# Loading the next sequence's first weights and x during the feed-forward, in a hybrid attention and DeltaNet block on 8 cores

## The chip, the cores and the metric

One Trainium2 chip, all 8 cores. Each core runs the same program on 2 of the 16 sequences, with no exchange between cores. The metric is the device time in microseconds of the slowest core. A trace holds one execution; its times run from the first instruction of a core. GpSimd is POOL in the rows, VectorE DVE, ScalarE ACT, TensorE PE, SyncE SP.

## The reference

For each sequence (2048 tokens, width 1024), cut to what matters here:

```
h    = rmsnorm(x, norm1_g)
proj = h @ w_in                      # NSA q, k, v and gates; DeltaNet q, k, v, z, b, a
q, k = partial_rope(...)             # sine and cosine of positions * inverse frequency
o_nsa = rmsnorm(gates . (compressed + selected + window attention))
o_gdn = gated delta rule over silu(causal_conv(qkv)), normed, gated by silu(z)
x    = x + concat(o_nsa, o_gdn) @ w_out
h    = rmsnorm(x, norm2_g)
x    = x + (silu(h @ w_gate) * (h @ w_up)) @ w_down
out  = rmsnorm(x, final_g)
```

## The kernel before

The program is written engine by engine, with semaphores set by hand. Each core does its two sequences one after the other, and each sequence in five stages with a barrier between them: `proj` (norm, transposes and the attention's projections, 16 tiles of 128 tokens), `gproj` (the DeltaNet's projection and convolution), `mix` (attention and DeltaNet), `out` (output projection, residual, second norm) and `ffn` (feed-forward, final norm, store). A barrier makes an engine wait until the others have finished their instructions of the stage; SP's stores of the results must also have landed (`out_st`).

How `proj` starts, by engine:

- SP issues its loads in the order of its program. For sequence 0: x tile 0, `cbf` (128x3104 bf16: masks, identity), `ropec`, `g1T` (these three are `first_in`, `sp_consts_first`), then in `sp_norm` the positions `posi`, x tiles 1 and 2, `esel`, nine further constants (`sp_consts`, `const_in`), then x tiles 3 to 15. Tile i goes to buffer i % 3 and waits for the `nhn` of tile i-3.
- VectorE waits for `first_in` and `posi`. `dve_norm` then computes the angles of the rotary embedding in a chain of eleven instructions: a cast of 128x16, two products, then on tiles of 512 elements casts, subtractions (two tensors in SBUF) and comparisons (TENSOR_SCALAR). The chain ends in `nang`. Later, for each tile, `dve_normed` scales x to `nhn` (TENSOR_SCALAR, f32 to bf16, SBUF to SBUF), and `dve_transposed` copies the transposed tile from PSUM to `hT`. The order is nhn 0, nhn 1, hT 0, hT 1, nhn 2 and so on.
- ScalarE (`act_norm`) first waits for GpSimd's memset of `Vtok` and for the chain, takes the sine, and then for each tile the sum of squares, a logarithm and an exponential (`nstat`), which `nhn` needs.
- GpSimd waits for `first_in`, issues in `pool_load_proj` the loads of weights, which are cast from f32 to bf16 on the way (`wqk` in two loads, `wtm`, `w1`, `w2`, `posT`, four tiles `gwb`), and then clears buffers in `pool_proj`; the last two of these are rows 64 to 96 of `QK`, eight planes (32x16384) and two planes (32x4096).
- TensorE (`pe_norm`, `pe_proj`) transposes `nhn`, then multiplies `hT` by `wqk` and `wtm`.

The stage `ffn` runs twice over the 22 weight blocks (`wgu`, loaded by GpSimd in `pool_ffn`) and 8 tiles of down-projection from `actT` and `wd`; SP loads x2 and stores the results in `sp_ffn`.

Two lines of the order matter most:

```
pool_program:  first_in.wait_ge(e, "all"); for s: pool_load_proj(e, s); pool_proj(e, s); barrier(...)
sp_program:    sp_load_x(e, 0, 0); sp_consts_first(e); for s: sp_norm(e, s); barrier(...) ...
```

Of the kernel before, what the change touches and what calls it, by code (L numbers as in the profile page):

```python
# [10 lines left out]
I32 = mybir.dt.int32  # L11
# [144 lines left out]
def build_program(tables, learning):  # L156
# [129 lines left out]
    XB0 = al.at
    xbuf = [al(f"xbuf{i}", [128, 515], F32) for i in range(2)]
    AC0 = al.at
    acc = [al(f"acc{i}", [128, 512], F32) for i in range(2)]
    vtmp = [al(f"vtmp{i}", [128, 512], BF16) for i in range(2)]  # L290
    sqb = [al(f"sqb{i}", [128, 512], BF16) for i in range(2)]

    n_xt = [al(f"n_xt{i}", [128, D], F32) for i in range(3)]
    al = Arena(XB0, "n")
    n_junk = al("junk", [128, D], BF16)
    n_stat = al("stat", [128, NT, 2], F32)
    posi = al("posi", [128, NT], I32)
    posf = al("posf", [128, NT], F32)
    assert al.at <= AC0
    al = Arena(AC0, "n")  # L300
    n_hn = [al(f"hn{i}", [128, D], BF16) for i in range(2)]
    angi = al("angi", [128, 2, NT, 16], I32)
    ang = al("ang", [128, 2, NT, 16], F32)

    al = Arena(B0)
# [43 lines left out]
    al = Arena(Q0 + 4 * T * 2, "f")  # L350
    wd = al("wd", [128, NFC, D], BF16)
    wgu = [al(f"wgu{i}", [128, 1024], BF16) for i in range(6)]
    al = Arena(al.at, "o")
    o_hn = [al(f"hn{i}", [128, D], BF16) for i in range(2)]
    o_junk = al("junk", [128, D], BF16)
    o_stat = al("stat", [128, NT, 2], F32)
    assert al.at <= V0
    al = Arena(V0, "f")
    actT = al("actT", [128, NFC, 1024], BF16)
    sgt = [al(f"sgt{i}", [128, 512], BF16) for i in range(2)]  # L360
    f_x2t = [al(f"x2t{i}", [128, D], F32) for i in range(2)]
# [61 lines left out]

    def sp_consts_first(e):
        for out, in_ in ((cbf[:], cbf_d[:]), (ropec[:], ropec_d[:]), (g1T[:], g1_d[:])):
            e.dma_start(out=out, in_=in_).then_inc(*first_in.up("all", 16))

    def sp_consts(e):
        for out, in_ in ((selc[:].rearrange("p a b -> p (a b)"), selc_d[:]), (nsag[:], nsag_d[:]), (cf32[:], cf32_d[:]),  # L430
                         (convw[:].rearrange("p a b -> p (a b)"), convw_d[:]), (gng[:], gng_d[:]), (g2T[:], g2_d[:]),
                         (fgb[:], fg_d[0:1, :].to_broadcast([128, D])), (dtb[:], gdnc_d[0:1, 4:8].to_broadcast([128, 4])),
                         (negA[:], gdnc_d[0:1, 0:4].to_broadcast([128, 4]))):
            e.dma_start(out=out, in_=in_).then_inc(*const_in.up("all", 16))
# [25 lines left out]

    def sp_norm(e, s):
        e.dma_start(out=posi[:], in_=pos_d[s]).then_inc(*pos_in.up(s, 16))
        for i in range(1 if s == 0 else 0, NT):
            if i == 3:
                for g in range(2):
                    e.dma_start(out=QK[64:96, 8 + g, :], in_=esel_d[:]).then_inc(*esel_in.up(s, 16))
                if s == 0:
                    sp_consts(e)
            sp_load_x(e, s, i)
# [58 lines left out]

    def pool_load_proj(e, s):
        for side in range(2):
            e.dma_start(out=wqk[:, side].rearrange("p k n -> p (k n)"), in_=wqk_d[side]).then_inc(*wqk_in.up(s, 16))
        e.dma_start(out=wtm[:].rearrange("p k n -> p (k n)"), in_=wtm_d[:]).then_inc(*wtm_in.up(s, 16))
        e.dma_start(out=w1[:].rearrange("p a l h -> p (a l h)"), in_=w1_d[:]).then_inc(*cw_in.up(s, 16))
        e.dma_start(out=w2[:], in_=w2_d[:]).then_inc(*cw_in.up(s, 16))
        if s == 0:
            e.dma_start(out=posT[:].rearrange("p a l -> p (a l)"), in_=posT_d[:]).then_inc(*cw_in.up(s, 16))
        for w in range(4):
            pool_load_gwb(e, s, w)  # L540

    GSEQ = []
# [28 lines left out]
    def pe_proj(e, s):  # L572
# [8 lines left out]
            t.then_inc(*p_pe.up(("T", s, i)))  # L581

        pe_norm(e, s, 0)
        esel_in.wait_ge(e, s)
        for i in range(NT):
            tsl = slice(i * 128, (i + 1) * 128)
            if i + 1 < NT:
# [941 lines left out]
    def pool_ffn(e, s):  # L1529
        for u in range(3, 2 * NFC):  # L1530
            pool_load_wgu(e, s, u)
            if u < NFC:
                e.dma_start(out=wd[:, u, :], in_=wd_d[:, u * D:(u + 1) * D]).then_inc(*wd_in.up(s, 16))
            if u < 6:
                e.dma_start(out=wd[:, u - 3, :], in_=wd_d[:, (u - 3) * D:(u - 2) * D]).then_inc(*wd_in.up(s, 16))

    def pe_ffn(e, s):
        nf = 0
        for th in range(2):
            for fc in range(NFC):  # L1540
# [12 lines left out]
            wd_in.wait_ge(e, s)
            for tl in range(8):
                i = th * 8 + tl
                if tl % 4 == 0:
                    f_dve.wait_ge(e, ("act", s, 2 * (th * NFC + NFC - 1) + tl // 4))
                for half in range(2):
                    if i:
                        f_dve.wait_ge(e, ("add", s, i - 1, half))  # L1560
                    for fc in range(NFC):
                        m_ = mm(e, ps[6 + half][:], actT[:, fc, tl * 128:(tl + 1) * 128], wd[:, fc, half * 512:(half + 1) * 512], fc == 0, fc == NFC - 1)
                    m_.then_inc(*f_pe.up(("down", s, i, half)))

    def act_ffn(e, s):
# [21 lines left out]
    def dve_ffn(e, s):  # L1587
        for th in range(2):
            for fc in range(NFC):
                u = th * NFC + fc  # L1590
                for tb in range(2):
                    n = 2 * u + tb
                    f_pe.wait_ge(e, ("up", s, u, tb))
                    f_act.wait_ge(e, ("silu", s, n))
                    if th and fc == 0:
                        f_pe.wait_ge(e, ("down", s, 7, 1))
                    tt(e, actT[:, fc, tb * 512:(tb + 1) * 512], ps[(2 * n + 1) % 6][:], sgt[n % 2][:], ALU.mult).then_inc(*f_dve.up(("act", s, n)))
            for tl in range(8):
                i = th * 8 + tl
                b = i % 2  # L1600
                fx2_in[b].wait_ge(e, (s, i))
                if i >= 2:
                    out_st[b].wait_ge(e, (s, i - 2))
                for half in range(2):
                    hs = slice(half * 512, (half + 1) * 512)
                    f_pe.wait_ge(e, ("down", s, i, half))
                    tt(e, f_x3t[b][:, hs], ps[6 + half][:], f_x2t[b][:, hs], ALU.add).then_inc(*f_dve.up(("add", s, i, half)))
                f_act.wait_ge(e, ("rstd", s, i))
                f_dve.wait_ge(e)
                stt(e, f_x3t[b][:], f_x3t[b][:], f_stat[:, 1:2], fgb[:], ALU.mult, ALU.mult).then_inc(*f_dve.up(("fin", s, i)))  # L1610

    def sp_ffn(e, s):
# [3 lines left out]
        for i in range(NT):  # L1616
# [50 lines left out]
            barrier(e, "dve", ("ffn", s))  # L1667

    def pool_program(e):
        first_in.wait_ge(e, "all")  # L1670
        for s in range(NSEQ):
            pool_load_proj(e, s)
            pool_proj(e, s)
            barrier(e, "pool", ("proj", s))
            pool_gproj(e, s)
            barrier(e, "pool", ("gproj", s))
# [144 lines left out]
```

## Time and profile before

| | |
|---|---|
| median of 3 runs | 2732.42 us (2730.81 to 2734.15) |
| the profiled execution | 2735.57 us |
| its span, slowest core (6) | 2734.0 us |
| spans of the eight cores | 2714.2 to 2734.0 us |
| TensorE busy, share of the span | 2279.0 us, 83% |
| VectorE, ScalarE, GpSimd | 54%, 48%, 23% |
| DMA traffic | 167.51 MB, mean 61 GB/s |

A row of a timeline says: start, duration, engine, line, operation, what is written and read, form, how many; in brackets the idle time ahead and what ended it. Rows that follow one another on an engine and are alike are merged, so "x2" with 15.15 is the stretch from the start of the first to the end of the second. A DMA's row on an engine is only its issue; the time from issue to landing stands in the list of DMA issues. Packets are the pieces that the DMA engines move; q0 is GpSimd's queue, q1 SP's.

### The profile page before, as it was taken

Reading aid. Unit: us, or ns where it says so; the run is one execution under the profiler, and the core shown is the slowest. Engines: PE = TensorE matmul, PEld = TensorE weight load, DVE = VectorE, ACT = ScalarE, POOL = GpSimd, SP = SyncE. Lnnn points to the kernel's source line nnn. Section 1 sums busy time; section 2 is a strip of 40 time slices with the busy share of each in tenths; the row PEclk is TensorE's granted clock in tenths of the full one; section 3 lists DMA queues with packets and bytes.
Section 4 is the critical chain, followed back from the end, with each engine's and each line's share of the span. In section 5 each row is a group of like instructions: output and inputs, shape, how many; then the busy total and the mean of one; then the engine's idle time right before and its main releaser. Section 6 shows DMA issues by size and latency. Waiting matters only on the chain.

```text
span 2734.0 us, 52871 instructions; the slowest of 8 cores (2714.2 to 2734.0 us)
## 1 busy us (share of the span) xinstructions
PE 2279.0 (83%) x17536; PEld 1300.8 (48%) x17716; DVE 1466.9 (54%) x2825; ACT 1316.3 (48%) x2751; POOL 628.5 (23%) x879
## 2 busy tenths in 40 slices
PE   4988667777878999999959885677778699999997
PEld 2544346565654444444435444455556444444443
DVE  5758777768665312221266786777676562222122
ACT  3868456677863211211146774577778531112111
POOL 3011133444430121010030112244345302200100
PEclk9989888999988999999978998899999799999999
DMA  7111000000008664442371110000000086744422
GB/s 168 58 20 28 1 5 6 6 6 10 6 6 239 127 115 93 113 77 47 100 168 40 24 24 2 5 6 6 9 6 6 8 266 118 116 99 98 75 52 93
DMA packets 65688, 167.51 MB, mean 61 GB/s; under 512 B 8976, under 2 KB 9104, under 8 KB 64656
## 3 DMA queue, kind: packets, MB, share of 16 engines
q0 software_dynamic: 40176, 77.85, 17.8%
q1 hardware_dynamic: 25248, 86.27, 9.4%
q8 instruction: 150, 2.46, 0.4%
q14 instruction: 114, 0.93, 0.1%
HBM read 208.37 MB, written 33.55 MB: 88 GB/s over the span
## 4 chain that ended last, share of the span: by engine, by line
PE 59%; DVE 18%; issue 10%; ACT 6%; POOL 3%; DMA 2%; DVEq 1%; ACTq 0%; POOLq 0%; SPq 0%
PE ps L399 57%; DVE s_gacc L413 4%; DVE s_gM L405 1%; DMA s_oxt<-x 1%; DVE s_sm L405 1%; ACT s_PT L402 1%; DVE s_Sst L405 1%; DVE s_gSbf L405 1%; ACT s_gacc L402 1%; DVEq L59 1%; ACT s_gxbuf L402 1%; DVE s_impsum L405 1%; DMA s_gn_xt<-x 1%; ACT s_gq L402 1%; POOL s_gEA L405 1%
## 5 line engine op out<-in xcount | busy, mean ns | idle before, releaser
L402 ACT ACTIVATE s_PT<-ps 128x512 bf16<-128x512 f32 (+3 forms) x1152 | 519.0, 502 | 215.0 <-PE ps L399 207.5
L399 PE MATMUL ps<-s_hT,s_fwgu 128*128 128x512 bf16 x2760 | 609.7, 381 | 7.2 <-DVE s_hT L405 4.2
L399 PEld LDWEIGHTS ps<-s_hT,s_fwgu 128*128 128x128 bf16 x2816 | 276.4, 98 | 339.6 <-issue 10.1
L399 PE MATMUL ps<-s_QK 96*128 96x512 bf16 (+3 forms) x1088 | 364.4, 347 | 27.3 <-ACT s_PT L402 25.5
L405 DVE TENSOR_TENSOR s_factT<-ps,s_fsgt 128x512 bf16<-128x512 f32 x176 | 121.8, 692 | 486.9 <-PE ps L399 479.5
L402 ACT ACTIVATE s_fsgt<-ps 128x512 bf16<-128x512 f32 x176 | 105.1, 597 | 485.3 <-PE ps L399 485.3
L399 PE MATMUL ps<-s_Vtok,s_PT 128*128 128x65 bf16 x3296 | 284.4, 198 | 24.7 <-DVE s_onsa L405 13.7
L399 PE MATMUL ps<-s_fwd,s_factT 128*128 128x512 bf16 x1380 | 303.1, 379 | 1.5
L399 PEld LDWEIGHTS ps<-s_Vtok,s_PT 128*128 128x128 bf16 x3296 | 218.9, 101 | 123.9 <-issue 51.0
L413 DVE SCALAR_TENSOR_TENSOR s_gacc<-s_gxbuf,s_convw,s_gacc 128x512 f32<-128x512 f32 x288 | 214.0, 750 | 55.0 <-ACT s_gacc L402 27.4
L399 PE MATMUL ps<-s_hT,s_gwb 128*128 128x512 bf16 x996 | 234.6, 383 | 8.6 <-DVE s_nbeta L409 6.8
L1439 POOL DMA_DIRECT2D s_fwgu<-wg x88 | 47.0, 534 | 762.1 <-PE ps L399 757.8
L399 PEld LDWEIGHTS ps<-s_fwd,s_factT 128*128 128x128 bf16 x1408 | 137.8, 98 | 166.1
L405 POOL TENSOR_TENSOR s_onsa<-s_onsa,s_tmpo 128x256 f32<-128x256 f32 x128 | 92.5, 723 | 436.7 <-DVE s_tmpo L405 436.7
L399 PE MATMUL ps<-s_cbf 128*128 128x128 bf16 (+1 forms) x736 | 172.4, 236 | 0.0
L402 ACT ACTIVATE s_fjunk<-s_fx3t 128x1024 bf16<-128x1024 f32 x32 | 33.8, 1056 | 254.7 <-DVE s_fx3t L405 254.7
L399 PEld LDWEIGHTS ps<-s_hT,s_gwb 128*128 128x128 bf16 x1024 | 94.9, 98 | 108.7 <-issue 11.5
L399 PEld LDWEIGHTS ps<-s_QK 96*128 96x128 bf16 x1088 | 110.1, 101 | 50.5 <-issue 39.4
L405 DVE TENSOR_TENSOR s_fx3t<-ps,s_fx2t 128x512 f32<-128x512 f32 x64 | 44.2, 691 | 157.8 <-PE ps L399 157.8
L399 PE MATMUL ps<-s_wqk,s_hT 128*128 128x512 bf16 x492 | 119.1, 393 | 1.3 <-issue 0.2
L405 DVE TENSOR_TENSOR s_gM<-ps,s_gM 128x512 bf16<-128x512 f32 x160 | 109.9, 687 | 14.8 <-PE ps L399 11.0
L402 ACT ACTIVATE s_gX<-ps 128x512 bf16<-128x512 f32 x160 | 95.9, 599 | 31.5 <-PE ps L399 30.4
(219 smaller groups left out, 3680.5 us busy)
## 6 DMA issues: line engine op xcount, KB each, us to landing
s_fwgu<-wg POOLq DMA_DIRECT2D x88, 256.0 KB, 4.7
s_fwgu<-wu POOLq DMA_DIRECT2D x88, 256.0 KB, 5.4
s_gn_xt<-x SPq DMA_DIRECT2D x32, 512.0 KB, 4.2
s_oxt<-x SPq DMA_DIRECT2D x32, 512.0 KB, 9.2
x2s<-s_ox2t SPq DMA_DIRECT2D x32, 512.0 KB, 6.7
s_fx2t<-x2s SPq DMA_DIRECT2D x32, 512.0 KB, 4.2
out<-s_fx3t SPq DMA_DIRECT2D x32, 512.0 KB, 2.9
s_fwd<-wd POOLq DMA_DIRECT2D x44, 256.0 KB, 6.7
```

The lines of the kernel that those rows point to most:

```text
L59: e.wait_ge(self.sem, v)
L399: return e.matmul(out, lhsT, rhs, start=start, stop=stop, skip_group_check=skip)
L402: return e.activation(out=out, in_=in_, func=func, **kw)
L405: return e.tensor_tensor(out=out, in0=in0, in1=in1, op=op)
L413: return e.scalar_tensor_tensor(out=out, in0=in0, scalar=scalar, in1=in1, op0=op0, op1=op1)
L1439: e.dma_start(out=wgu[rg][:], in_=wg_d[u % NFC]).then_inc(*wgu_in[rg].up((s, u), 16))
```

## The change

1. `pool_load_proj` is split. `pool_load_first` (`wqk`, `wtm`) is issued by GpSimd ahead of the wait for `first_in` in sequence 0, and for sequence 1 at the end of `pool_ffn` of sequence 0, with the four `gwb` behind it. The rest (`w1`, `w2`, `posT`, in sequence 0 also `gwb`) is issued behind the memsets of `pool_proj` and a wait for the fourth `nhn`.
2. SP loads only the first 1056 columns of `cbf` in `first_in`; the rest is the first of the ten constants, and `esel` and the constants come between x tiles 7 and 8 instead of before tile 3. TensorE waits for `esel` at the end of `proj`. x tiles 0 and 1 of sequence 1 are loaded in `sp_ffn`, ahead of the last store.
3. The memory is laid out so that these buffers lie beside those of the feed-forward; `actT` is in two pieces.

```diff
-    wqk = al("wqk", [128, 2, 8, 512], BF16)
-    wtm = al("wtm", [128, 8, NTM], BF16)
...
+    actT_a = Arena(Q0, "f")("actTa", [128, 8, 1024], BF16)
+    al = Arena(F0, "f")
+    actT_b = al("actTb", [128, NFC - 8, 1024], BF16)
...
+    al = Arena(al.at, "p")
+    n_xt = [al(f"xt{i}", [128, D], F32) for i in range(2)] + [n_xt2]
+    wqk = al("wqk", [128, 2, 8, 512], BF16)
+    wtm = al("wtm", [128, 8, NTM], BF16)
+    gwb = [al(f"wb{i}", [128, 1024], BF16) for i in range(4)]
...
     def sp_consts_first(e):
-        for out, in_ in ((cbf[:], cbf_d[:]), (ropec[:], ropec_d[:]), (g1T[:], g1_d[:])):
+        for out, in_ in ((cbf[:, 0:1056], cbf_d[:, 0:1056]), (ropec[:], ropec_d[:]), (g1T[:], g1_d[:])):
...
     def sp_norm(e, s):
         e.dma_start(out=posi[:], in_=pos_d[s]).then_inc(*pos_in.up(s, 16))
-        for i in range(1 if s == 0 else 0, NT):
-            if i == 3:
+        for i in range(2 if s else 1, NT):
+            if i == 8:
...
-    def pool_load_proj(e, s):
+    def pool_load_first(e, s):
         for side in range(2):
             e.dma_start(out=wqk[:, side].rearrange("p k n -> p (k n)"), in_=wqk_d[side]).then_inc(*wqk_in.up(s, 16))
         e.dma_start(out=wtm[:].rearrange("p k n -> p (k n)"), in_=wtm_d[:]).then_inc(*wtm_in.up(s, 16))
+
+    def pool_load_proj(e, s):
         e.dma_start(out=w1[:].rearrange("p a l h -> p (a l h)"), in_=w1_d[:]).then_inc(*cw_in.up(s, 16))
...
-        for w in range(4):
-            pool_load_gwb(e, s, w)
...
+        if s + 1 < NSEQ:
+            pool_load_first(e, s + 1)
+            for w in range(4):
+                pool_load_gwb(e, s + 1, w)
...
+        if s + 1 < NSEQ:
+            sp_load_x(e, s + 1, 0)
+            sp_load_x(e, s + 1, 1)
         store(NT - 1)
...
     def pool_program(e):
-        first_in.wait_ge(e, "all")
         for s in range(NSEQ):
+            if s == 0:
+                pool_load_first(e, s)
+            first_in.wait_ge(e, "all")
+            pool_proj(e, s)
+            n_dve.wait_ge(e, ("hn", s, 3))
             pool_load_proj(e, s)
-            pool_proj(e, s)
+            if s == 0:
+                for w in range(4):
+                    pool_load_gwb(e, s, w)
```

GpSimd at the start of the program, before:

```order
L533 DMA s_wqk<-wqk 128x4096 [waits first_in]
L533 DMA s_wqk<-wqk 128x4096
L534 DMA s_wtm<-wtm 128x2304
L535 DMA s_w_99<-w 128x4096
L536 DMA s_w_100<-w 128x192
L538 DMA s_posT<-posT 128x32
...
L557 MEMSET s_Vtok 128x64
...
L568 MEMSET s_QK 32x16384 [waits proj_pool]
L569 MEMSET s_QK 32x4096
```

GpSimd at the start of the program, in the change (`pwqk`, `pwtm` and `pwb` are `wqk`, `wtm` and `gwb` at their new place):

```order
L539 DMA s_pwqk<-wqk 128x4096 x2
L540 DMA s_pwtm<-wtm 128x2304
L563 MEMSET s_Vtok 128x64 [waits first_in]
...
L574 MEMSET s_QK 32x16384 [waits proj_pool]
L575 MEMSET s_QK 32x4096
L543 DMA s_w_97<-w 128x4096 [waits norm_dve]
L544 DMA s_w_98<-w 128x192
L546 DMA s_posT<-posT 128x32
L560 DMA s_pwb_199<-wfm 128x1024
```

The loads of `wqk` and `wtm` moved ahead of the wait for `first_in`, all other loads behind the memsets, and the memsets directly behind `first_in`.

GpSimd where sequence 1 starts, in the change:

```order
L1445 DMA s_fwgu_177<-wg 128x1024 [waits ffn_pe]
L1446 DMA s_fwgu_178<-wu 128x1024
L539 DMA s_pwqk<-wqk 128x4096 x2
L540 DMA s_pwtm<-wtm 128x2304
L560 DMA s_pwb_199<-wfm 128x1024
...
L563 MEMSET s_Vtok 128x64 [waits ffn_pe,ffn_act,ffn_dve,out_st0,out_st1]
```

The first instruction behind the barrier is now the memset of `Vtok`; before it was the first of nine loads, and the memsets followed these.

SP at the start of the program, in the change:

```order
L465 DMA s_pxt_195<-x 128x1024
L433 DMA s_cbf<-cbf 128x1056
L433 DMA s_ropec<-ropec 128x32
L433 DMA s_g1T<-g 128x8
L468 DMA s_posi<-pos 128x16
L465 DMA s_pxt_196<-x 128x1024
L465 DMA s_n_xt_108<-x 128x1024
L465 DMA s_pxt_195<-x 128x1024 [waits norm_act,norm_dve]
```

The order of the first seven loads is the one of before, with a shorter `cbf`; `esel` and the constants, which stood ahead of the eighth, have moved behind x tile 7.

## Rows read from the trace of the kernel before

**Rows 1.** Spans and mean granted TensorE clock of two cores.

```profile
core 3: 2730.0 us, clock 0.931
core 6: 2734.0 us, clock 0.930
```

**Rows 2.** Chain of work that ended last, core 6: start, us, what.

```profile
32.42 18.09 DMA s_gn_xt<-x
```

**Rows 3.** Timeline of GpSimd, core 6, start of sequence 0.

```profile
9.74 1.27 POOL L533 DMA_DIRECT2D s_wqk<-wqk  x2 [9.06 <-DMA s_g1T<-g]
...
15.34 0.42 POOL L557 MEMSET s_Vtok<- 128x64 bf16 x1
...
18.05 13.74 POOL L568 MEMSET s_QK<- 32x16384 bf16 x1
31.74 4.05 POOL L569 MEMSET s_QK<- 32x4096 bf16 x1
```

**Rows 4.** Timeline of VectorE, core 6, start of sequence 0.

```profile
9.46 0.17 DVE L475 CAST s_nposf<-s_nposi 128x16 f32<-128x16 int32 x1 [8.12 <-DMA s_nposi<-pos]
...
10.60 0.29 DVE L409 TENSOR_SCALAR s_nang<-s_nang 128x256 f32<-128x256 f32 x1
...
14.81 0.69 DVE L405 TENSOR_TENSOR s_nang<-s_nang,s_tab 128x512 f32<-128x512 f32 x1
21.19 15.15 DVE L409 TENSOR_SCALAR s_nhn<-s_gn_xt,s_nstat 128x1024 bf16<-128x1024 f32 x2 [5.68 <-ACT s_nstat L402]
...
39.87 0.74 DVE L409 TENSOR_SCALAR s_nhn<-s_gn_xt,s_nstat 128x1024 bf16<-128x1024 f32 x1
```

**Rows 5.** Timeline of ScalarE, core 6, start of sequence 0.

```profile
17.18 0.63 ACT L402 ACTIVATE s_tab<-s_nang 128x512 f32<-128x512 f32 x1
...
22.73 0.20 ACT L402 ACTIVATE s_nstat<-s_nstat 128x1 f32<-128x1 f32 x1
```

**Rows 6.** Timeline of all engines, core 6, start of sequence 1.

```profile
1370.76 1.05 POOL L533 DMA_DIRECT2D s_wqk<-wqk  x2 [102.68 <-DMA out<-s_fx3t]
...
1371.38 0.17 DVE L475 CAST s_nposf<-s_nposi 128x16 f32<-128x16 int32 x1 [3.97 <-DMA s_nposi<-pos]
...
1373.45 0.43 DVE L485 CAST s_tab<-s_nangi 128x512 f32<-128x512 int32 x1
...
1379.59 13.74 POOL L568 MEMSET s_QK<- 32x16384 bf16 x1
...
1382.85 15.03 DVE L409 TENSOR_SCALAR s_nhn<-s_gn_xt,s_nstat 128x1024 bf16<-128x1024 f32 x2 [5.38 <-ACT s_nstat L402]
```

**Rows 7.** Timeline of VectorE, core 3, start of sequence 0.

```profile
21.63 15.15 DVE L409 TENSOR_SCALAR s_nhn<-s_gn_xt,s_nstat 128x1024 bf16<-128x1024 f32 x2 [5.68 <-ACT s_nstat L402]
```

**Rows 8.** Matmuls of tile `gwb`, sequence 0, core 3, then core 6: ns, first to last start.

```profile
L399 PE MATMUL ps<-s_hT,s_gwb x512: 376/379/631, 147.7 to 283.6; 128*128 128x512 bf16 x171
...
L399 PE MATMUL ps<-s_hT,s_gwb x498: 376/379/634, 154.7 to 290.0; 128*128 128x512 bf16 x166
```

**Rows 9.** DMA queues, core 6, packets, MB, share: 16 to 22 us, then 2 to 7.5.

```profile
q0 software_dynamic: 132, 0.97, 98.6%
q1 hardware_dynamic: 133, 0.07, 5.2%
...
q1 hardware_dynamic: 585, 1.40, 94.0%
```

**Rows 10.** Timeline of SP's queue, core 6.

```profile
9.09 0.71 SPq L434 DMA_DIRECT2D s_gng<-gng  x1
9.84 0.59 SPq L434 DMA_DIRECT2D s_g2T<-g  x1
```

**Rows 11.** DMA issues of core 6, with us from issue to landing.

```profile
s_gng<-gng SPq DMA_DIRECT2D x1, 0.5 KB, 10.7
s_g2T<-g SPq DMA_DIRECT2D x1, 4.0 KB, 17.5
```

**Rows 12.** Costliest groups of the page: busy us, mean ns.

```profile
L399 PE MATMUL ps<-s_fwd,s_factT 128*128 128x512 bf16 x1380 | 303.1, 379 | 1.5
```

More of the change, by code:

```diff
@@ L281, in build_program @@
     posT = al("posT", [128, 2, 16], BF16)
-    assert al.at <= B0
+    n_hn = [al(f"n_hn{i}", [128, D], BF16) for i in range(2)]
+    n_junk = al("n_junk", [128, D], BF16)
+    n_stat = al("n_stat", [128, NT, 2], F32)
+    posi = al("posi", [128, NT], I32)
+    posf = al("posf", [128, NT], F32)
+    angi = al("angi", [128, 2, NT, 16], I32)
+    ang = al("ang", [128, 2, NT, 16], F32)
+    n_xt2 = al("n_xt2", [128, D], F32)
+    PROJ_END = al.at
     al = Arena(B0, "g")
-    gwb = [al(f"wb{i}", [128, 1024], BF16) for i in range(4)]
-    XB0 = al.at
     xbuf = [al(f"xbuf{i}", [128, 515], F32) for i in range(2)]
-    AC0 = al.at
     acc = [al(f"acc{i}", [128, 512], F32) for i in range(2)]
@@ L291, in build_program @@
     sqb = [al(f"sqb{i}", [128, 512], BF16) for i in range(2)]
[L293 to L303, printed above, removed]
+    CONV_END = al.at
     al = Arena(B0)
@@ L352, in build_program @@
     wgu = [al(f"wgu{i}", [128, 1024], BF16) for i in range(6)]
+    F0 = al.at
     al = Arena(al.at, "o")
@@ L357, in build_program @@
     assert al.at <= V0
-    al = Arena(V0, "f")
-    actT = al("actT", [128, NFC, 1024], BF16)
+    actT_a = Arena(Q0, "f")("actTa", [128, 8, 1024], BF16)
+    al = Arena(F0, "f")
+    actT_b = al("actTb", [128, NFC - 8, 1024], BF16)
     sgt = [al(f"sgt{i}", [128, 512], BF16) for i in range(2)]
@@ L364, in build_program, with actT @@
     f_stat = al("stat", [128, 8], F32)
+    assert PROJ_END <= al.at
+    al = Arena(al.at, "p")
+    n_xt = [al(f"xt{i}", [128, D], F32) for i in range(2)] + [n_xt2]
+    wqk = al("wqk", [128, 2, 8, 512], BF16)
+    wtm = al("wtm", [128, 8, NTM], BF16)
+    assert CONV_END <= al.at
+    gwb = [al(f"wb{i}", [128, 1024], BF16) for i in range(4)]
+    def actT(fc):
+        return actT_a[:, fc, :] if fc < 8 else actT_b[:, fc - 8, :]
     n_pe, n_act, n_dve = sig("norm_pe"), sig("norm_act"), sig("norm_dve")
@@ L425, in sp_consts_first @@
     def sp_consts_first(e):
-        for out, in_ in ((cbf[:], cbf_d[:]), (ropec[:], ropec_d[:]), (g1T[:], g1_d[:])):
+        for out, in_ in ((cbf[:, 0:1056], cbf_d[:, 0:1056]), (ropec[:], ropec_d[:]), (g1T[:], g1_d[:])):
             e.dma_start(out=out, in_=in_).then_inc(*first_in.up("all", 16))
     def sp_consts(e):
-        for out, in_ in ((selc[:].rearrange("p a b -> p (a b)"), selc_d[:]), (nsag[:], nsag_d[:]), (cf32[:], cf32_d[:]),
+        for out, in_ in ((cbf[:, 1056:NCBF], cbf_d[:, 1056:NCBF]), (selc[:].rearrange("p a b -> p (a b)"), selc_d[:]), (nsag[:], nsag_d[:]), (cf32[:], cf32_d[:]),
                          (convw[:].rearrange("p a b -> p (a b)"), convw_d[:]), (gng[:], gng_d[:]), (g2T[:], g2_d[:]),
@@ L583, in pe_proj @@
         pe_norm(e, s, 0)
-        esel_in.wait_ge(e, s)
         for i in range(NT):
@@ L634, in pe_proj @@
         const_in.wait_ge(e, "all")
+        esel_in.wait_ge(e, s)
         mm(e, ps[0][:, 0:64], ltriT, g_all[:].rearrange("p a b -> p (a b)"), True, True)
@@ L1561, in pe_ffn @@
                     for fc in range(NFC):
-                        m_ = mm(e, ps[6 + half][:], actT[:, fc, tl * 128:(tl + 1) * 128], wd[:, fc, half * 512:(half + 1) * 512], fc == 0, fc == NFC - 1)
+                        m_ = mm(e, ps[6 + half][:], actT(fc)[:, tl * 128:(tl + 1) * 128], wd[:, fc, half * 512:(half + 1) * 512], fc == 0, fc == NFC - 1)
                     m_.then_inc(*f_pe.up(("down", s, i, half)))
@@ L1596, in dve_ffn @@
                         f_pe.wait_ge(e, ("down", s, 7, 1))
-                    tt(e, actT[:, fc, tb * 512:(tb + 1) * 512], ps[(2 * n + 1) % 6][:], sgt[n % 2][:], ALU.mult).then_inc(*f_dve.up(("act", s, n)))
+                    tt(e, actT(fc)[:, tb * 512:(tb + 1) * 512], ps[(2 * n + 1) % 6][:], sgt[n % 2][:], ALU.mult).then_inc(*f_dve.up(("act", s, n)))
             for tl in range(8):
```

## Prediction

> **What bounds the kernel now.** I read the spans of the cores first [rows 1]: the time is that of the slowest core, 6, with 2734.0 us; core 3 has 2730.0. The median of the runs, 2732.42 us, is 3.15 below the profiled execution's 2735.57. Inside the stages TensorE works nearly all the time, and the change touches no arithmetic, so only the two places where a sequence starts can move. There I read the chain of waits [rows 2], then GpSimd, VectorE and ScalarE in order of time [rows 3 to 6].
>
> At the start of sequence 0 nothing runs on TensorE until the first normalized tiles exist. VectorE's chain of angles begins when `posi` has landed, at 9.46, and ends at 15.50 (14.81 + 0.69). The sine follows, and 4.0 us behind it (17.18 to 21.19) comes the first `nhn`. Then see the pair of `nhn` [rows 4]: 15.15 us for two, where the third takes 0.74 alone. It ends at 36.34, 0.55 behind the end of GpSimd's second memset of `QK` (31.74 + 4.05 = 35.79) [rows 3]. So **GpSimd's memset of 13.74 us holds a VectorE operation of this kind off until it is over.** By what form is it held? `nhn` is a TENSOR_SCALAR from SBUF to SBUF; the chain of angles has the same operation on the same kind of operands. At the start of sequence 1 it is the same picture: memset at 1379.59, pair from 1382.85 to 1397.88 [rows 6]. I call the end of the pair N; all of the projection follows it at a fixed distance. N is 36.34 on core 6, 36.78 on core 3 (21.63 + 15.15) [rows 7].
>
> The Trainium skill's page "SBUF — State Buffer", section "Who interferes with whom", states that copy, cast and tensor_scalar in a two-port mode and a GpSimd instruction exclude each other for a whole instruction, while an operation with two SBUF inputs is held only by a GpSimd instruction that reads. The pair of `nhn` agrees with the first half (15.15 against 0.74). No row tests the second; if the subtractions of the chain were held as well, the sum below would grow by 0.8 us a sequence.
>
> On core 6 there is one more wait, 18.09 us from the issue of x tile 3 to its landing [rows 2]. Core 3 escapes it: its projection of the DeltaNet group starts at 147.7, core 6's at 154.7 [rows 8].
>
> **The change, part by part, sequence 0.**
> 1. `wqk` and `wtm` no longer wait for `first_in`. GpSimd issues them at about 1.1 (SP's first DMA too comes right behind the opening barrier) instead of 9.74 [rows 3], 8.6 us earlier. Nothing needs them before N. But `ropec`, `g1T` and `posi`, which open the whole program through `first_in` and `pos_in`, are issued just behind, and now take turns with 8 KB packets. In its place behind `wqk`, `g1T` stands as `g2T` did: 27.3 - 8.6 = 18.7. Bounds: as `gng`, 11.2; with eight turns more at the same price, 7.5, 26.2. I take F = 19 for `first_in` (before: it released GpSimd at about 9.1), nearest to `g2T`, as the 776 KB of x and `cbf` ahead are mostly through before the first `wqk` packet. `posi`, one place on, lands eight turns of 0.73 later, at 25. The shorter `cbf` (512 KB less, at 1.40 MB in 5.5 us [rows 9]: 2.0 us) is within F.
> 2. GpSimd's memsets come ahead of the other loads: `Vtok` to `QK` is 2.7 us, so `QK` starts at 21.8 and ends at 35.5. `posi` is inside: the first cast is held to 35.5, its two products run beside the second memset, and the TENSOR_SCALAR behind them is held again to 39.0 (the second memset's own share of its 4.05 is 3.5; the rest was its wait for `nhn`). From there to the end of the chain is 4.9 (10.60 to 15.50): 43.9. Sine 0.1 later, first `nhn` 4.0 later: 48.0. The second statistic ends 1.85 us behind the first (22.73 + 0.20, and `nhn` 0.1 behind it, against 21.19) [rows 5], and `nhn` takes 0.75: **N = 50.6**, or F + 31.6.
> 3. Core 3: 50.6 - 36.8 = +13.8. Core 6: +14.3, less the wait for tile 3, which goes since `w1` and `gwb` now follow the fourth `nhn` and the constants the eighth tile: 7.0 later than core 3 with N 0.4 earlier, so -7.4.
>
> **Sequence 1.** `wqk`, `wtm`, `gwb` and two x tiles are loaded beside the feed-forward. Their cover is the last eight tiles of its down-projection (303.1 us for 32 tiles, 9.5 each [rows 12]), 76 us in which that stage asks only for x2, two tiles ahead; so they cost nothing, and without that cover their turns would make x2 late as they did tile 3. They also win nothing: in the kernel before they landed before N too, behind the same memset. What moves is the memset. GpSimd passed the barrier at about 1370.3 (first DMA 1370.76) and now starts `Vtok` there: `QK` at 1373.0 instead of 1379.59. VectorE's chain still starts at 1371.38, because `posi` is still loaded behind the barrier. Its second cast, due at 1373.45, is caught: held to about 1386.9, subtraction, TENSOR_SCALAR held to the end of the second memset, 1390.6, end of chain 1393.2, N 6.7 later at 1399.9, against 1397.88: **+2.1**. If the second cast gets in, +0.9; if the first is caught, +3.4. Loads of `w1` and `w2` behind the fourth `nhn` are needed only at the end of the projection, and `esel` now at its end.
>
> **Sum.** Core 3: 2730.0 + 13.8 + 2.1 = 2745.9. Core 6: 2734.0 + 14.3 - 7.4 + 2.1 = 2743.0. Core 3 becomes the slowest, 11.9 above 2734.0: 2747.5 for a profiled execution, **2744 us** for the median. With F from 11.2 to 26.2 and sequence 1 from +0.9 to +3.4 this case spans 2735 to 2753. A measurement of this kernel can tell about 0.2%, 5.5 us, from no change.
>
> **Rivals.**
> A is the case above, 0.62.
> B: the early `wqk` does not hold up `first_in`, because its first packets come when the small loads are through. For it: `gng`, issued 0.65 before `wqk`, took 10.7 us, of which its own eight turns are 6 to 7.5, so the turns began only some 3 us behind the issue of `wqk`, and the small loads now have little ahead of them. Against: one late engine of 16 is enough. Then F is 7.1 (9.1 less 2.0) and `posi` 7.4; only the two comparisons of the chain are held, the second to F + 20.3, N = F + 28.1 = 35.2, core 3 -1.6 + 2.1 = 2730.5, core 6 lower: 2729 for the median, 0.16. The Trainium skill's "DMA: Bandwidth & Descriptors", section "Rules for kernel authors", says to issue a DMA early and wait for it late; B is what that would give. Its section "Queues, rings and completion order" has an engine alternate between queues packet by packet, and with that the 132 and 133 packets agree.
> C, the other side: the chain of angles is not held by a memset; only `nhn` is. Then the earlier memset is a gain. It decides if the 512-element casts and comparisons start inside the memset and still take 0.4 us. Sequence 1: N = end of memset 1386.8 + 4.5 = 1391.3, -6.6. Sequence 0 with F = 19: 35.5 + 4.5 = 40.0, +3.2. Core 3: 2726.6, 2725 for the median; with F as in B 2713. 0.14; against it speaks that it is the same operation as `nhn`, with no other difference than size.
> D: as A, and the constants, now 12 DMAs between tiles 7 and 8, make tile 8 late, as tile 3 was: up to 7.4 us more, 2751. The issue of each takes about 0.7 us (9.09 to 9.84 [rows 10]), 9 us in all, against three tiles of slack. 0.08.
>
> **Range and chances.** 2727 to 2753: it holds A, B and most of D and leaves out C and the far tail of F. Slower by over 0.2%: A and D, 0.70 (a little of A stays within). Within: B and rests, 0.16. Faster: 0.14.
>
> **What would show it.** `first_in` releasing GpSimd near 19 and not 7; the first cast of `posf` lasting to the end of the memset; N near 50; no wait for tile 3 on core 6; in sequence 1 a cast or comparison of over 10 us where `nhn` was long, and `nhn` at 0.75; the feed-forward unchanged. If casts inside the memset stay at 0.4 us, the reasoning on sequence 1 is wrong; if `g1T` lands before 10, that on sequence 0.

## The result, and the profile after

The changed kernel takes 2771.39 us (median of 4, 2761.3 to 2786.55) against 2732.42 for the kernel before: a ratio of 1.0147 with an interval of 1.0076 to 1.0218. It is slower, as forecast, but by 29 to 39 us where 12 were forecast, and outside the range. Run again on another chip (below) it gave 1.0109 (1.009 to 1.0128), some 30 us, which is the better figure: in the first profiled execution cores 0 and 1 lost a further 15 us in the second feed-forward at a lower granted clock. Some executions of every kernel, the one before too, take longer, with a lower granted clock on one die, and the medians and ratios in this document leave them out.

The spans of the cores and their granted clock, after:

```profile
core 1: 2778.7 us, clock 0.920
core 2: 2761.6 us, clock 0.928
core 3: 2750.4 us, clock 0.930
core 4: 2761.4 us, clock 0.930
```

One view shows the extra of core 1: the groups of instructions from 1300 us on, first core 1, then core 3 (busy us, mean ns of one):

```profile
L405 PE MATMUL ps<-s_hT,s_fwgu 128*128 128x512 bf16 x1436 | 327.2, 393 | 2.0 <-DVE s_hT L411 2.0
...
L405 PE MATMUL ps<-s_hT,s_fwgu 128*128 128x512 bf16 x1421 | 309.9, 381 | 2.2 <-DVE s_hT L411 2.2
```

The same matmul takes 393 ns on core 1 and 381 on core 3. Cores 2, 4 and 7, with 2761 to 2764, are free of this, and theirs is the time to be explained; the starts are shown on cores 1 and 3, where they are alike but for what is said of sequence 1.

**Start of sequence 0.** GpSimd's timeline, core 1 (compare [rows 3]):

```profile
1.55 1.20 POOL L539 DMA_DIRECT2D s_pwqk<-wqk  x2 [0.86 <-POOLq L157]
...
21.70 0.38 POOL L563 MEMSET s_Vtok<- 128x64 bf16 x1 [18.43 <-DMA s_g1T<-g]
...
24.38 13.74 POOL L574 MEMSET s_QK<- 32x16384 bf16 x1
38.07 3.53 POOL L575 MEMSET s_QK<- 32x4096 bf16 x1
```

VectorE's, core 1, then two rows of core 3 (compare [rows 4, 7]):

```profile
25.38 12.77 DVE L481 CAST s_posf<-s_posi 128x16 f32<-128x16 int32 x1 [24.05 <-DMA s_posi<-pos]
38.26 0.76 DVE L411 TENSOR_TENSOR s_ang<-s_posf,s_ropec 128x256 f32<-128x256 f32 x2
39.13 2.62 DVE L415 TENSOR_SCALAR s_ang<-s_ang 128x256 f32<-128x256 f32 x1
...
45.58 0.69 DVE L411 TENSOR_TENSOR s_ang<-s_ang,s_tab 128x512 f32<-128x512 f32 x1
...
51.88 0.75 DVE L415 TENSOR_SCALAR s_n_hn<-s_pxt,s_n_stat 128x1024 bf16<-128x1024 f32 x1 [5.38 <-ACT s_n_stat L408]
53.80 0.75 DVE L415 TENSOR_SCALAR s_n_hn<-s_pxt,s_n_stat 128x1024 bf16<-128x1024 f32 x1 [1.17 <-ACT s_n_stat L408]
```

These rows hold the whole chain of the forecast: the wait for `g1T` ends at 21.70, a cast of 16 elements lasts 12.77 us where it took 0.17, the two products run at 0.76 beside the second memset, the TENSOR_SCALAR behind them is held again for 2.62, and each `nhn` is back at 0.75. N is 54.55 on core 3 (53.80 + 0.75), 17.8 later than before (36.78); 13.8 were forecast.

Why `g1T` was so late stands in the list of DMA issues (core 1; KB, then us from issue to landing) and in the packets of 8 to 18 us:

```profile
s_ropec<-ropec SPq DMA_DIRECT2D x1, 16.0 KB, 12.6
...
s_g1T<-g SPq DMA_DIRECT2D x1, 4.0 KB, 19.2
...
s_posi<-pos SPq DMA_DIRECT2D x1, 8.0 KB, 22.4
...
q0 software_dynamic: 196, 1.47, 97.5%
q1 hardware_dynamic: 196, 0.02, 2.8%
```

In these 10 us GpSimd's queue moved 196 packets and SP's 196, one for one: 16 engines x 10 / 196 = 0.82 us a turn. SP's queue moved 0.02 MB at that price.

**Between tiles 7 and 8.** Then comes what I had given 0.08. SP's queue, core 1; the longest waits of 60 to 120 us, core 3; the matmuls of `gwb`, core 3, then 6 (compare [rows 8]):

```profile
73.79 1.08 SPq L472 DMA_DIRECT2D s_QK<-esel  x2
...
80.11 3.09 SPq L440 DMA_DIRECT2D s_dtb<-gdnc  x1
83.24 2.26 SPq L440 DMA_DIRECT2D s_negA<-gdnc  x1
85.65 1.73 SPq L465 DMA_DIRECT2D s_n_xt<-x  x1
...
ACT s_n_junk L408 <- DMA s_n_xt<-x: 7.5, 1, 7.5
...
PE ps L532 <- DVE s_n_hn L415: 6.7, 1, 6.7
...
L405 PE MATMUL ps<-s_hT,s_pwb x512: 376/379/631, 175.2 to 310.7; 128*128 128x512 bf16 x171
...
L405 PE MATMUL ps<-s_hT,s_pwb x512: 376/379/631, 174.9 to 310.7; 128*128 128x512 bf16 x171
```

The issue of the twelve DMAs takes SP from 73.79 to 85.5, 11.7 us; tile 8 is issued only then and lands 12.8 later (chain of waits of core 1). ScalarE waits for it, 7.0 us on core 1, 7.5 on core 3, 6.2 to 8.4 over the cores. From N to the first matmul of `gwb` are now 120.7 us on core 3 against 110.9 before (147.7 - 36.8).

**Start of sequence 1.** All engines of core 3 (compare [rows 6]); the last matmul of the feed-forward ends at 1378.74. The last row is of core 4:

```profile
1387.36 0.72 DVE L481 CAST s_posf<-s_posi 128x16 f32<-128x16 int32 x1 [4.41 <-DMA s_posi<-pos]
...
1388.64 13.74 POOL L574 MEMSET s_QK<- 32x16384 bf16 x1
1389.06 13.48 DVE L415 TENSOR_SCALAR s_ang<-s_ang 128x256 f32<-128x256 f32 x1
...
1402.64 3.63 DVE L489 CAST s_angi<-s_ang 128x512 int32<-128x512 f32 x1
...
1410.33 1.28 ACT L408 ACT_TABLE_LOAD   x1 [28.82 <-DVE s_ang L411]
...
1417.67 0.75 DVE L415 TENSOR_SCALAR s_n_hn<-s_pxt,s_n_stat 128x1024 bf16<-128x1024 f32 x1 [1.30 <-ACT s_n_stat L408]
...
1397.64 13.39 DVE L415 TENSOR_SCALAR s_tab<-s_ang 128x512 f32<-128x512 f32 x1
```

On core 3 the memset catches the first TENSOR_SCALAR, and the first 512-element cast waits out the second memset. Which operation is caught depends on the core: core 6 is as core 3, core 5 has the second cast held (13.87 us), and cores 0, 1, 2, 4 and 7 have the first comparison held (core 4 above). The second `nhn` ends 39.7 behind the feed-forward (1418.42 - 1378.74); in the trace of before it was 35.0 on this core (1393.21 - 1358.22): +4.7. On core 4 it is 37.7 instead of 34.6, +3.1. Behind the chain stands the sine's table load, 1.28 us, before the sine itself.

Core 4 shows the sum best. Its N is 17.5 later (54.67 for 37.18), the distance to `gwb` is some 9.5 longer, the second N is 3.1 later: 30.1 of the 31.9 us by which its span grew (2729.5 to 2761.4). Along core 3 the starts lose 17.8 + 9.8 + 4.7 = 32.3 us, but its span grew by 20.4 only. The other 12 came back in the two output stages, where VectorE waited 13.3 and 15.1 us for x loads before and 0.5 and 1.7 after. Cores with these waits end some 15 us behind those without, in both kernels, and they are not always the same ones (3, 4 and 6 among them before, 2, 4 and 7 after); no run isolates why. From slowest core to slowest core the kernel loses about 30.

### The profile page after: what moved, and what is told of

The parts are those of the page before. It is cut to its first block, busy times and chain, and to the rows that moved or that the text cites. A ratio compares the mean times of both kernels' runs of the same rounds, so it can differ in the third digit from the quotient of the medians.

```text
span 2778.7 us, 53054 instructions; the slowest of 8 cores (2750.4 to 2778.7 us)
## 1 busy us (share of the span) xinstructions
PE 2318.9 (83%) x17716; PEld 1309.0 (47%) x17716; DVE 1470.7 (53%) x2825; ACT 1317.2 (47%) x2751; POOL 628.7 (23%) x879
## 4 chain that ended last, share of the span: by engine, by line
PE 60%; DVE 18%; issue 9%; ACT 6%; POOL 3%; DMA 2%; DVEq 1%; SPq 0%; ACTq 0%; POOLq 0%
PE ps L405 58%; DVE s_gacc L419 4%; DVE s_gM L411 1%; DVE s_sm L411 1%; DVE s_gSbf L411 1%; DVE s_Sst L411 1%; ACT s_gacc L408 1%; ACT s_PT L408 1%; DMA s_posi<-pos 1%; DVEq L59 1%; ACT s_gxbuf L408 1%; ACT s_gq L408 1%; DVE s_impsum L411 1%; POOL s_gEA L411 1%; DVE s_tab L415 1%
## 5 line engine op out<-in xcount | busy, mean ns | idle before, releaser
L405 PE MATMUL ps<-s_hT,s_fwgu 128*128 128x512 bf16 x2816 | 627.3, 387 | 4.1 <-DVE s_hT L411 4.1
L405 PE MATMUL ps<-s_Vtok,s_PT 128*128 128x65 bf16 x3296 | 284.8, 198 | 22.1 <-DVE s_onsa L411 13.8
L405 PE MATMUL ps<-s_hT,s_pwb 128*128 128x512 bf16 x1024 | 239.1, 384 | 6.0 <-DVE s_nbeta L415 6.0
L411 DVE TENSOR_TENSOR s_factTb<-ps,s_fsgt 128x512 bf16<-128x512 f32 x112 | 77.5, 692 | 312.6 <-PE ps L405 312.6
L405 PE MATMUL ps<-s_fwd,s_factTb 128*128 128x512 bf16 x896 | 203.8, 379 | 0.0
L405 PE MATMUL ps<-s_cbf 128*128 128x128 bf16 (+1 forms) x768 | 187.1, 245 | 0.0
L408 ACT ACTIVATE s_fjunk<-s_fx3t 128x1024 bf16<-128x1024 f32 x32 | 33.8, 1057 | 254.7 <-DVE s_fx3t L411 254.7
L405 PEld LDWEIGHTS ps<-s_hT,s_pwb 128*128 128x128 bf16 x1024 | 95.1, 98 | 109.4 <-issue 12.6
L411 DVE TENSOR_TENSOR s_factTa<-ps,s_fsgt 128x512 bf16<-128x512 f32 x64 | 44.3, 692 | 189.0 <-PE ps L405 187.9
L405 PEld LDWEIGHTS ps<-s_fwd,s_factTb 128*128 128x128 bf16 x896 | 87.7, 98 | 105.7
L405 PE MATMUL ps<-s_pwqk,s_hT 128*128 128x512 bf16 x512 | 121.8, 393 | 0.0
L405 PE MATMUL ps<-s_fwd,s_factTa 128*128 128x512 bf16 x512 | 120.9, 379 | 0.0
```

What stands on the lines that cost most here:

```text
L405: return e.matmul(out, lhsT, rhs, start=start, stop=stop, skip_group_check=skip)
L408: return e.activation(out=out, in_=in_, func=func, **kw)
L411: return e.tensor_tensor(out=out, in0=in0, in1=in1, op=op)
```

## Experiments

The first four were run together, beside the kernel before at a median of 2734.3 us. Where a ratio stands, it is the comparison with the kernel before in the same batch. The next four share a second chip (before: 2736.1), the last two a third (2732.9).

### e1_consts_early: the constants back ahead of tile 3

```diff
-            if i == 8:
+            if i == 3:
```

> The changed kernel with esel and the ten constants back ahead of x tile 3 of each sequence; all else as changed. Theory (three separate costs: turns in the DMA queues, VectorE held by the memset, constants ahead of tile 8): the constants are queued behind posi and x and transfer while VectorE is held, so first_in (21.6), posi (25.3) and the end of the second nhn N (54.3) stay, and the distance from N to the first matmul of the DeltaNet projection falls from 120 to 111 us: about 9 us faster than the changed kernel, near 2752. Rival (tile 8 is late because of w1 and gwb, not because of the constants): the distance stays at 120 and the time at 2761.

Measured: 2755.34 us, ratio 1.0074 (1.0058 to 1.009). N stays at 54.9 on core 3 and the distance to `gwb` is 111.0 again:

```profile
54.18 0.75 DVE L415 TENSOR_SCALAR s_n_hn<-s_pxt,s_n_stat 128x1024 bf16<-128x1024 f32 x1 [1.17 <-ACT s_n_stat L408]
...
L405 PE MATMUL ps<-s_hT,s_pwb x512: 376/379/631, 165.9 to 301.6; 128*128 128x512 bf16 x171
```

So the constants' place costs 9.7 us of distance, and some 9 of the time (ratio 1.0074 against 1.0109 in the repeat of the change). The account of tile 8, from SP's queue and the DMA issues of both kernels on core 3: here tile 8 is issued at 77.62 and lands 8.5 later, at 86.1, and ScalarE takes it up at 90.7, so it had 4.6 to spare. In the change it is issued at 84.34, 6.7 later, and takes 13.5, 5.0 more: 6.7 + 5.0 - 4.6 = 7.1, and the wait was 7.5. The other 2.3 of the distance come on the tiles behind it; no row tells them apart.

### e2_memset_sliced: the memsets of QK out of the way of VectorE

Ten memsets of one plane, each behind a later `nhn`, at the end of `proj`'s work for GpSimd:

```diff
-        e.memset(QK[64:96, 0:8, :], 0.0).then_inc(*p_pool.up("m"))
-        e.memset(QK[64:96, 10:12, :], 0.0).then_inc(*p_pool.up("m"))
+        for i, plane in enumerate((0, 1, 2, 3, 4, 5, 6, 7, 10, 11)):
+            n_dve.wait_ge(e, ("hn", s, 4 + i))
+            e.memset(QK[64:96, plane, :], 0.0).then_inc(*p_pool.up("m"))
```

> The changed kernel with the two long memsets of QK cut into ten of 32x2048, each issued behind one of the nhn 4 to 13; all else as changed. Theory: nothing holds the chain of angles, so N = landing of posi 25.4 + 6.0 + 8.0 = 39.5 in sequence 0 (from 54.3) and about 9 + 14 = 23.5 behind the end of the feed-forward in sequence 1 (from 38 to 40): 30 us faster than the changed kernel, 2731, where the DMA turns and tile 8 still cost what they did. Rival (the cast lasts 12.8 us for another reason, for instance a DMA that still writes posi): N stays above 50 and the time at 2761. A memset of 1.7 us may hold one nhn for up to 1.7 us.

Measured: 2732.33 us, ratio 0.9991 (0.998 to 1.0002). VectorE, core 6:

```profile
25.43 0.17 DVE L481 CAST s_posf<-s_posi 128x16 f32<-128x16 int32 x1 [24.08 <-DMA s_posi<-pos]
...
38.68 0.75 DVE L415 TENSOR_SCALAR s_n_hn<-s_pxt,s_n_stat 128x1024 bf16<-128x1024 f32 x1 [1.17 <-ACT s_n_stat L408]
```

`posi` is as late as in the change, but the cast takes 0.17 again. N is 39.4 instead of 54.4, and in sequence 1 it comes 22.3 behind the feed-forward instead of 38 to 40. The memset's hold is shown as the cause of both; it is worth 32 us of the slowest core. The kernel of before had its own part of this hold too, at its pair of `nhn` [rows 4, 6] (12 us of N a sequence, by b1 below), and so this kernel, in which `posi` and tile 8 are still late, is only level with it.

### e3_wqk_behind_first_in: the first weights behind the small loads again

```diff
+            first_in.wait_ge(e, "all")
             if s == 0:
                 pool_load_first(e, s)
-            first_in.wait_ge(e, "all")
             pool_proj(e, s)
```

> The changed kernel with the loads of wqk and wtm of sequence 0 behind the wait for first_in, still ahead of the memsets. Theory: first_in passes near 7.1 to 7.5 instead of 21.6, posi near 7.5 to 8; the QK memset starts 5.1 later, near 12.4, so at most the last two comparisons or the first nhn are held: N between 31 and 37 (from 54.3), 17 to 23 us faster than the changed kernel: 2738 to 2744. Rival (first_in was late for another reason, such as the order or the size of SP's own loads): first_in stays near 20 and the time at 2761.

Measured: 2743.3 us, ratio 1.0021 (0.9993 to 1.0048). GpSimd and VectorE, core 2:

```profile
6.92 1.26 POOL L539 DMA_DIRECT2D s_pwqk<-wqk  x2 [6.24 <-DMA s_g1T<-g]
...
6.62 0.17 DVE L481 CAST s_posf<-s_posi 128x16 f32<-128x16 int32 x1 [5.28 <-DMA s_posi<-pos]
...
12.32 13.68 DVE L415 TENSOR_SCALAR s_tab<-s_ang 128x512 f32<-128x512 f32 x1
26.11 0.69 DVE L411 TENSOR_TENSOR s_ang<-s_ang,s_tab 128x512 f32<-128x512 f32 x1
```

`first_in` is there at 6.9 instead of 21.7: the early `wqk` held the small loads up, as rival B denied. The memset still catches the chain, now at its last comparison, and N is 34.9, earlier than before, and close to the 35.2 that rival B had worked out for a `first_in` near 7. The time is some 20 us under the change, but no gain, since tile 8 (`gwb` again some 120 behind N) and sequence 1 still cost what they cost.

### e4_seq1_loads_back: the loads of sequence 1 behind the barrier, ahead of the memsets

```diff
-        if s + 1 < NSEQ:
-            pool_load_first(e, s + 1)
-            for w in range(4):
-                pool_load_gwb(e, s + 1, w)
...
+            if s:
+                pool_load_first(e, s)
+                for w in range(4):
+                    pool_load_gwb(e, s, w)
             pool_proj(e, s)
```

> The changed kernel, but wqk, wtm and the four gwb of sequence 1 are loaded behind the barrier, ahead of the memsets, as before the change; x tiles 0 and 1 are still loaded in the feed-forward. Theory: the loads themselves are on no path, but six DMA issues put the memsets back by 3 to 5 us, so the chain of angles of sequence 1 gets through: end of feed-forward to N back from 38-40 to 35 us, and N to the first matmul of the DeltaNet projection stays at 111.5: 3 to 5 us faster than the changed kernel, near 2757. Rival (the early loads of sequence 1 are worth something that other costs cover): slower than the changed kernel.

Measured: 2761.6 us (2757.0 to 2776.0), ratio 1.011 (1.0072 to 1.0148), the same as the change within the noise. The trace does; core 6, with the feed-forward's end at 1384.60:

```profile
1400.09 13.74 POOL L574 MEMSET s_QK<- 32x16384 bf16 x1
1405.13 13.26 DVE L415 TENSOR_SCALAR s_n_hn<-s_pxt,s_n_stat 128x1024 bf16<-128x1024 f32 x2 [5.38 <-ACT s_n_stat L408]
```

The memset catches the pair of `nhn` again, and N comes 33.8 behind the feed-forward. So the 3 to 5 us of sequence 1 are the moved memset's. That they are not the loads' is shown by e2, which keeps the early loads and has N at 22.3. What it is worth in the time stays unmeasured.

### b1_before_memset_sliced: the sliced memset in the kernel before

The edit of e2, in the kernel before.

> The kernel before, with the two long memsets of QK cut into ten of 32x2048 behind nhn 4 to 13. Theory (the memset holds VectorE): N falls from 36.3 to 23.8 in sequence 0 and from 35.1 to 22.8 behind the end of the feed-forward in sequence 1. In sequence 0 x tile 3 still lands near 50 on some cores, behind the constants and the turns of the weights, so little of the 12.5 stays there; of the 12.3 in sequence 1 all. Time 2734 - 12 to 2734 - 20: 2714 to 2722. Rival (the start is bound by the loads): N and time stay.

Measured: 2726.3 us, ratio 0.9966 (0.9953 to 0.998). N falls to 24.4, as expected, but the time by only 9 us where 12 to 20 were expected: a miss. Core 1, the chain of waits, then VectorE, then TensorE in sequence 1:

```profile
22.57 29.54 DMA s_gn_xt<-x
...
54.26 0.75 DVE L409 TENSOR_SCALAR s_nhn<-s_gn_xt,s_nstat 128x1024 bf16<-128x1024 f32 x1 [15.44 <-ACT s_nstat L402]
...
1393.13 6.51 PE L399 MATMUL ps<-s_wqk,s_hT 128*128 128x512 bf16 x16 [3.34 <-DMA s_wqk<-wqk]
```

Tile 3 is issued earlier, at 22.57, and lands no earlier (52.1), behind the constants in its own queue and in turns with the weights in GpSimd's; no run separates the two. On this core the wait took more than the gain: `gwb` starts at 156.1, in the kernel before at 148.2. In sequence 1, where all of the gain was expected to stay, N comes 12 us earlier, but now TensorE waits for `wqk`, 3.3 to 4.2 us on cores 1, 2, 4 and 7. With N early, the loads of sequence 1 behind the barrier do come late.

### b2_before_wqk_early: only the early weights, in the kernel before

```diff
-        first_in.wait_ge(e, "all")
         for s in range(NSEQ):
+            pool_load_first(e, s)
+            first_in.wait_ge(e, "all")
             pool_load_proj(e, s)
```

> The kernel before, with only the loads of wqk and wtm of sequence 0 ahead of the wait for first_in. Theory (turns): first_in passes near 22 instead of 9.1 and posi near 26; the memset starts near 29, in the middle of the chain of angles, so N is near 55 (from 36.3); the constants have long landed, so N to the first matmul of the DeltaNet projection is 111 to 114; sequence 1 as before. Time 2734 + 14 to 18: 2748 to 2752. Rival (only together with the other moves does it cost): N near 36 and 2734.

Measured: 2751.88 and 2753.46 us, against 2736.1. VectorE, core 7:

```profile
27.79 0.63 DVE L475 CAST s_nposf<-s_nposi 128x16 f32<-128x16 int32 x1 [26.45 <-DMA s_nposi<-pos]
...
32.00 13.38 DVE L409 TENSOR_SCALAR s_tab<-s_nang 128x512 f32<-128x512 f32 x1
```

The memset catches the first comparison, and N is 57.96 on this core instead of 36.56. Three lines of the change alone make the kernel before some 17 us slower, by the same late `first_in` and `posi`.

### f1_all_mended: the three costs taken out of the change

The edits of e2 and e3, and the constants given out two at a time:

```diff
+            sp_load_x(e, s, i)
+            if i == 6:
                 for g in range(2):
                     e.dma_start(out=QK[64:96, 8 + g, :], in_=esel_d[:]).then_inc(*esel_in.up(s, 16))
...
+            if s == 0 and i >= 7:
+                for out, in_ in sp_consts(e)[2 * (i - 7):2 * (i - 6)]:
+                    e.dma_start(out=out, in_=in_).then_inc(*const_in.up("all", 16))
```

> The changed kernel with the memsets sliced, wqk and wtm of sequence 0 behind first_in, esel behind x tile 6 and the constants two at a time behind x tiles 7 to 11. Theory: first_in 6.3, posi 6.6, chain ends 12.7, N = 20.6; wqk lands near 25, 2 to 4 us after it could be used; N to the first matmul of the DeltaNet projection 112 to 116; sequence 1 N 22.8 behind the end of the feed-forward: 2734 - 12 - 12 = 2705 to 2712. Rival (constants late whatever the place): N to first matmul near 120 and 2716.

Measured: 2706.72 us, ratio 0.9898 (0.9884 to 0.9912): faster than both kernels. Core 7, the slowest:

```profile
7.08 0.17 DVE L481 CAST s_posf<-s_posi 128x16 f32<-128x16 int32 x1 [5.74 <-DMA s_posi<-pos]
...
21.30 0.75 DVE L415 TENSOR_SCALAR s_n_hn<-s_pxt,s_n_stat 128x1024 bf16<-128x1024 f32 x1 [1.17 <-ACT s_n_stat L408]
...
L405 PE MATMUL ps<-s_hT,s_pwb x512: 376/379/634, 136.6 to 272.2; 128*128 128x512 bf16 x171
```

The three causes together account for the loss and for more: N is 22.1, `gwb` 114.5 behind it. The new layout of the memory is in this kernel too, and so isn't where the change lost. There is no wait for tile 3 as in b1. Here the constants follow tile 7 and `w1`, `w2` and `gwb` the fourth `nhn`, both by the change; one or both of these moves pay once N is early, and no run separates them. What issuing `wqk` behind `first_in` costs shows too: on core 7 TensorE waits 1.67 us for it.

### f2_all_mended_pos_early: the positions of sequence 1 loaded in the feed-forward too

```diff
         if s + 1 < NSEQ:
+            sp_load_pos(e, s + 1)
             sp_load_x(e, s + 1, 0)
```

> As f1_all_mended, and the positions of sequence 1 are loaded in the feed-forward too. Theory: VectorE's chain in sequence 1 starts when the last store has landed instead of 1.0 to 1.5 us later, N 21.5 behind the end of the feed-forward: 1 to 1.5 us faster than f1_all_mended, at the edge of what can be told. Rival: the sine's table load or GpSimd's small memsets end later anyway: the same time.

Measured: 2707.6 us, ratio 0.9898 (0.9882 to 0.9914), the same as f1. VectorE starts its chain with the release of the barrier, but N is 22.5 to 22.9 behind the feed-forward, as it was in f1 (22.3 to 22.8). The rival held.

### g1_change_again

> The change itself once more, on another chip, to fix the size of the loss: the eight runs so far reached from 2761 to 2787, and in the profiled one two cores spent 15 us more in the second feed-forward at a lower granted clock. From the starts of the two sequences alone (N 17.7 later, tile 8 9 to 10 later, the second N 3 to 5 later, less what the output stage gives back) I expect 2761 to 2764, a ratio of 1.010 to 1.012. Rival: the lower clock in the feed-forward belongs to the change; then the median stays at 2770 or above.

Measured: 2763.5 us (2762.5 to 2765.1, before 2732.9), ratio 1.0109 (1.009 to 1.0128). Spans:

```profile
core 1: 2761.9 us, clock 0.929
...
core 4: 2759.6 us, clock 0.929
```

The clock of 0.920 is gone, and with it the 15 us of core 1: they are no part of the change's cost.

### g2_mended_seq1_loads_back: f1 without the loads beside the feed-forward

The edit of e4, in f1.

> All mended, but with wqk, wtm and the four gwb of sequence 1 loaded behind the barrier again instead of beside the feed-forward: what is that part of the change worth once nothing covers it? Theory: wqk is issued about 7.3 behind the last matmul of the feed-forward and takes 17.8, so it lands about 25 behind it, against an N of 22.8 behind it; and x tile 3 then takes turns with gwb and comes some 6 us late. So 3 to 8 us more than the mended kernel in the same batch's terms, 2710 to 2715, ratio 0.991 to 0.993. Rival: the loads were hidden anyway, and the time is that of the mended kernel, 2706 to 2708, ratio 0.990.

Measured: 2709.3 us (2709.2 to 2709.5), ratio 0.991 (0.9894 to 0.9926). Core 4, the chain of waits, then TensorE:

```profile
1354.76 17.34 DMA s_pwqk<-wqk
...
1372.61 5.65 PE L405 MATMUL ps<-s_pwqk,s_hT 128*128 128x512 bf16 x15 [0.86 <-DMA s_pwqk<-wqk]
```

`wqk` comes 0.86 us late on this core, and the 6 us for tile 3 that I expected didn't appear. Against f1's 0.9898 the ratio is 0.0012 higher, about 3 us, and the two intervals overlap. So what the change is named for, the loads beside the feed-forward, is worth about 3 us here by these figures, and is not told apart from nothing.

## Why the prediction was right or wrong

**Right: direction and two mechanisms.** Part 1 put `first_in` at 19 and `posi` at 25; they released their engines at 21.7 and 25.4. e3 and b2 show the cause, and rival B falls. How near the two figures came is in part luck. The 19 stood on one landing of core 6, 17.5 us for `g2T`, which took 7.3 on core 3 of the same trace; and `posi` came 3.7 behind `first_in` where 5.8 were reckoned, which made up for most of what `first_in` was late. Part 2 said which operations the memset holds: in sequence 0 all of it came, the held cast, the two free products, the second hold. e2 shows the cause, and rival C falls. The Trainium skill's "SBUF — State Buffer", section "Who interferes with whom", whose second half no row of before tested, now agrees with the trace: 0.76 us for two products beside the memset, 12.77 for a cast of 16 elements. The Trainium skill's "DMA: Bandwidth & Descriptors", section "Rules for kernel authors", asks for early issue; here b2 shows early issue costing some 17 us, while the alternation in that page's section "Queues, rings and completion order" agrees with 196 against 196 packets. The feed-forward did stay unchanged: from its first matmul to its last 457.9 us before and 457.7 in g1, core 4, sequence 0.

**Wrong: the constants between tiles 7 and 8.** This is the step that failed. The case I took as likeliest let tile 8 pass at no cost ("all of the projection follows it at a fixed distance"), and rival D had 0.08 and "up to 7.4". It came in every core: the distance from N to `gwb` is 120 to 122 us, +9.8 on core 3, and e1 takes 9.7 of it back. Two errors lie in "9 us in all, against three tiles of slack". The issue took 11.7 us, of which `dtb` and `negA` took 3.09 and 2.26 instead of 0.7 each. And the slack was 4.6 us, not three tiles: tile 8 can be issued only when tile 5 has given its buffer free, 13.1 us before it is needed (e1: 77.62 to 90.7), and its landing takes 8.5 of these, in the change 13.5. I had counted core 6's wait for tile 3 as gone (-7.4), and on every core a wait of 6.2 to 8.4 for tile 8 came up instead. With the 9.8 in the sum and all else as forecast it would have been 2754, just above the range.

**Mis-sized terms.** N: +17.8 for +13.8. Of the 4.0, 2.7 is `first_in` (F 21.7 for 19, core 1) and 1.3 the sine's table load, as end of chain to N is 8.0 (46.27 to 54.32, core 1) and not 6.7 (of the 1.7 between chain and sine in sequence 0 of before, all of which I had put down to a wait for GpSimd, 1.28 is this load); `posi` moved nothing, since the held cast ends with the memset. Sequence 1: +4.7 on core 3 for +2.1, again 1.3 of it the table load; the rest is that the first TENSOR_SCALAR was caught, close to the +3.4 I gave for the first cast. Over the cores it is +3.0 to +5.2, least where a comparison was caught; only core 5 had the second cast held, as forecast. With core 3's figures the terms add up to 12 forecast + 4.0 + 9.8 + 2.6 = 28, measured 30.

## What to carry to other kernels

Price a load by the turns its queue takes, not by its bytes: here a large load that ran beside the small ones that open the program delayed them by a packet of its own for each of theirs (196 against 196). A long instruction on GpSimd has an address in VectorE's program: before moving it, write down which operations lie beside it now and which will then, since slicing it behind later tiles was worth 32 us in the changed kernel, more than the move back of any load. In the kernel before the same edit was worth 9, as the next waits were close behind. And a block of small DMA issues inside a ring of x tiles must be priced by its issue time plus the landing of the tile behind it.

## What the runs showed of the hardware that was not expected

- A 4 KB load took 19.2 us and a 16 KB one 12.6 beside a queue that moved 1.47 MB in 196 packets.
- The issue of two small loads, `dtb` and `negA`, took 3.09 and 2.26 us on SP where others took 0.4 to 0.7. It is not their form: the same two took 0.44 and 0.45 on core 3 of the kernel before. Why, no run shows.
- Beside a memset of 13.74 us a cast of 16 elements took 12.77 us; with the memset moved away (e2) it took 0.17, started at the same 25.4 us.
- The same matmul of the feed-forward took 393 ns on two cores in one execution (clock 0.920) and 381 on the others; it did not come back in g1.
